# A new order for the last input chunk of a decode-and-prefill layer on eight cores

## The edit

The last chunk's matmuls now come in the order recurrence input, values, recurrence gates, keys, queries, gate branch. The recurrence of the last chunk is placed between the weight splits on ScalarE and VectorE instead of between the attention items. The loads of both caches and the stores of the convolution state are issued behind the recurrence input instead of behind the key loads; PSUM banks and waits follow the order.

```diff
@@ -371,6 +371,15 @@
                 load_vb(p)
             load_va(0)
             load_va(1)
+            e.wait_ge(xa_done, JT * NC)
+            for j in range(JT):
+                e.dma_start(ks[:, j, 0:CACHED], a["cache_k"][:, j]).then_inc(smp_loaded, 16)
+            e.wait_ge(xa_out, NC)
+            e.dma_start(o["p_conv_a"], xe[:, :, C:C + HA]).then_inc(conv_stored, 16)
+            e.dma_start(o["s_conv_a"], xe[:, :, XW:XW + HA]).then_inc(conv_stored, 16)
+            for i in range(JT):
+                part = slice(2 * i, min(2 * i + 2, CACHED // P))
+                e.dma_start(vs[:, part], a["cache_v"][:, part]).then_inc(smp_loaded, 16)
             e.wait_ge(v_done, 2 * LAST + 3)
             for n in range(RAW):
                 load_s(n)
@@ -378,6 +387,8 @@
             e.dma_start(o["v"][0:P], vd[1][:]).then_inc(out_stored, 16)
             e.dma_start(o["v"][P:C], vd[2][:]).then_inc(out_stored, 16)
             e.dma_start(o["v"][C:C + SS], vnew[0:SS]).then_inc(out_stored, 16)
+            for n in range(RAW, N_OWN - 1):
+                load_s(n)
 
             e.wait_ge(k_done, 2 * NC)
             e.wait_ge(k_stored, 16 * LAST)
@@ -388,35 +399,25 @@
                 e.dma_start(kf2[:, i], a["k_all"][c, :, :, lo:lo + P]).then_inc(keys_loaded, 16)
             for c in range(FAR3):
                 e.dma_start(kf3[:, c], a["k_all"][c]).then_inc(keys_loaded, 16)
-            for n in range(RAW, N_OWN):
-                load_s(n)
+            load_s(N_OWN - 1)
 
             e.wait_ge(roped, 2 * NC + 2)
-            load_va(2)
             for i in range(2):
                 e.dma_start(msk[i][:, DENSE + N2:KEYS], a["mask_far"]).then_inc(msk_far_loaded, 16)
-            e.wait_ge(xa_done, JT * NC)
-            for j in range(JT):
-                e.dma_start(ks[:, j, 0:CACHED], a["cache_k"][:, j]).then_inc(smp_loaded, 16)
-            e.wait_ge(xa_out, NC)
-            e.dma_start(o["p_conv_a"], xe[:, :, C:C + HA]).then_inc(conv_stored, 16)
-            e.dma_start(o["s_conv_a"], xe[:, :, XW:XW + HA]).then_inc(conv_stored, 16)
+            load_va(2)
             for n in range(AT_OUT, AT_OUT + RAW):
                 load_s(n)
-            for i in range(JT):
-                part = slice(2 * i, min(2 * i + 2, CACHED // P))
-                e.dma_start(vs[:, part], a["cache_v"][:, part]).then_inc(smp_loaded, 16)
             for p in range(3, STEP3 + 1):
                 load_vb(p)
                 if p == 4:
                     load_va(3)
+                if p == 5:
+                    e.wait_ge(ya_done, 3)
+                    e.dma_start(x1[:], a["x_own"]).then_inc(x1_loaded, 16)
+                    e.dma_start(o["lru_h"], h_out[:]).then_inc(stored, 16)
                 if p == 12:
                     e.dma_start(o["k"], kd[:, :, NEAR:]).then_inc(stored, 16)
                     e.dma_start(o["k_smp"], ks_new[:]).then_inc(stored, 16)
-                if p == 13:
-                    e.wait_ge(ya_done, 3)
-                    e.dma_start(x1[:], a["x_own"]).then_inc(x1_loaded, 16)
-                    e.dma_start(o["lru_h"], h_out[:]).then_inc(stored, 16)
             e.wait_ge(masked, STEP3 - 1)
             e.dma_start(msk[0][:, 0:HALO_KEYS], a["mask_halo"]).then_inc(msk_loaded[0], 16)
             e.wait_ge(masked, STEP3)
@@ -480,7 +481,7 @@
                 if c:
                     e.wait_ge(h_done, 4 * c)
                 for j in range(JT):
-                    src = ps[:, 4 + j, 0:XW] if c == LAST else ps[:, 2 + j // 2, C * (j % 2):C * (j % 2) + C]
+                    src = ps[:, j, 0:XW] if c == LAST else ps[:, 2 + j // 2, C * (j % 2):C * (j % 2) + C]
                     e.activation(r_[:, j, 0:xcols(c)], src, ACT.Sigmoid, bias=lru_v[:, 0, j:j + 1]).then_inc(sig_r, 1)
 
             def gates_i(c):
@@ -521,8 +522,8 @@
                     e.wait_ge(zeroed, 1)
                 e.wait_ge(xa_done, JT * (c + 1))
                 if c == LAST:
-                    e.activation(xe[:, :, XW - SS + HA:], ps[:, 4:4 + JT, SMP], ACT.Copy)
-                e.activation(xe[:, :, HA:HA + C], ps[:, 4:4 + JT, OWN] if c == LAST else ps[:, 0:JT, 0:C], ACT.Copy).then_inc(xa_out, 1)
+                    e.activation(xe[:, :, XW - SS + HA:], ps[:, 0:JT, SMP], ACT.Copy)
+                e.activation(xe[:, :, HA:HA + C], ps[:, 0:JT, OWN] if c == LAST else ps[:, 0:JT, 0:C], ACT.Copy).then_inc(xa_out, 1)
 
             def tap0(c):
                 e.wait_ge(xa_out, c + 1)
@@ -545,7 +546,7 @@
                 e.wait_ge(*done)
                 if m:
                     e.wait_ge(roped, m)
-                b = (m % 2) * 2 + (4 if m < 2 * NC else 0)
+                b = (m % 2) * 2 + (0 if m // 2 == LAST else 4)
                 e.activation(raw[:, :, 0:n], ps[:, b:b + 2, 0:n], ACT.Identity, scale=scale).then_inc(raw_out, 1)
 
             def take_v(c, m):
@@ -553,7 +554,7 @@
                 if c == LAST:
                     if m == 2:
                         e.wait_ge(v_stored[0], 16 * LAST)
-                    src, dst = ((ps[:, 6], vd[1][:]), (ps[:, 7], vd[2][:]), (ps[0:SS, 2], vnew[0:SS]))[m]
+                    src, dst = ((ps[:, 6], vd[1][:]), (ps[:, 7], vd[2][:]), (ps[0:SS, 5], vnew[0:SS]))[m]
                 else:
                     if c:
                         e.wait_ge(v_stored[m], 16 * c)
@@ -617,31 +618,34 @@
             gates_i(LAST - 1)
             rate(LAST - 1)
             decay(LAST - 1)
+            root_of_u(LAST - 1)
+            take_xa(LAST)
+            tap0(LAST)
             take_v(LAST, 0)
-            root_of_u(LAST - 1)
             take_v(LAST, 1)
+            split_xc(LAST)
             take_v(LAST, 2)
+            gates_r(LAST)
+            split_s(0)
+            gates_i(LAST)
+            split_s(1)
+            rate(LAST)
+            decay(LAST)
+            split_s(2)
             take_pair(2 * LAST, W, (k_done, 2 * LAST + 1), 1.0)
-            split_s(0)
-            split_s(1)
+            root_of_u(LAST)
             take_pair(2 * LAST + 1, W, (k_done, 2 * LAST + 2), 1.0)
-            split_s(2)
             split_s(3)
             take_pair(2 * NC, W, (s_done, 2), -SCALE)
             split_s(4)
             split_s(5)
             take_pair(2 * NC + 1, W, (s_done, 4), -SCALE)
             split_s(6)
-            take_xa(LAST)
-            tap0(LAST)
-            split_s(7)
-            split_xc(LAST)
             for j in range(JT):
                 e.wait_ge(s_done, JT + j + 1)
                 e.activation(gl[:, j], ps[:, j, 0:W], ACT.Gelu_apprx_tanh).then_inc(gelu_done, 1)
-            gates_r(LAST)
-            gates_i(LAST)
-            rate(LAST)
+                if j == 0:
+                    split_s(7)
 
             def probs(p):
                 e.wait_ge(masked, p + 1)
@@ -682,11 +686,7 @@
                 if 0 <= i - 2 < TILES:
                     take_yb(i - 2)
 
-                if i == 2:
-                    decay(LAST)
-                if i == 6:
-                    root_of_u(LAST)
-                if i == 10:
+                if i == 3:
                     e.wait_ge(ya_done, 3)
                     e.activation(y_hi[:, 0:JT], ya[:], ACT.Copy).then_inc(yhi_done, 1)
                 if i == STEP3 + 1:
@@ -978,21 +978,26 @@
             input_scale(LAST - 1)
             scan_inputs(LAST - 1)
             scan(LAST - 1)
-            keys(LAST, 0)
+            conv(LAST)
+            e.wait_ge(xch_done, NC)
+            e.tensor_tensor(xc_lo[:], xc[:], xc_hi[:].bitcast(F32), ALU.subtract).then_inc(xcl_done, 1)
             split_s(0)
             split_s(1)
+            split_s(2)
+            keys(LAST, 0)
+            rest_of_one(LAST)
+            gated_input(LAST)
+            input_scale(LAST)
             keys(LAST, 1)
-            split_s(2)
             split_s(3)
+            scan_inputs(LAST)
+            scan(LAST)
+            split_s(4)
             queries(0)
-            split_s(4)
             split_s(5)
+            split_s(6)
             queries(1)
-            split_s(6)
-            conv(LAST)
             split_s(7)
-            e.wait_ge(xch_done, NC)
-            e.tensor_tensor(xc_lo[:], xc[:], xc_hi[:].bitcast(F32), ALU.subtract).then_inc(xcl_done, 1)
 
             def mask(p):
                 e.wait_ge(scored, p + 1)
@@ -1046,25 +1051,15 @@
                 if 0 <= i - 2 < TILES:
                     take_yb(i - 2)
 
-                if i == 3:
-                    rest_of_one(LAST)
-                if i == 4:
-                    gated_input(LAST)
-                if i == 5:
-                    input_scale(LAST)
-                if i == 7:
-                    scan_inputs(LAST)
-                if i == 8:
-                    scan(LAST)
                 if i - 1 in EARLY_SPLITS:
                     split_s(AT_OUT + EARLY_SPLITS.index(i - 1))
-                if i == 9:
+                if i == 0:
                     e.wait_ge(gelu_done, JT)
                     e.wait_ge(h_carried, NC)
```

(50 more changed lines are left out.)

## The computation

```python
h = rmsnorm(x, p['g_mix'])
z = h @ p['w_in']
xa, ga, q, k, v = jnp.split(z, [D_LRU, 2 * D_LRU, 2 * D_LRU + D_ATT, 2 * D_LRU + 2 * D_ATT], axis=-1)
xa_c = causal_dwconv(jnp.concatenate([conv_a_hist, xa], axis=1), p['conv_a_w'], p['conv_a_b'])
# rg_lru:
r = jax.nn.sigmoid(block_diag(xa_c, w_r, b_r))
gi = jax.nn.sigmoid(block_diag(xa_c, w_i, b_i))
log_a = -LRU_C * r * jax.nn.softplus(-lam)
a = jnp.exp(log_a)
u = jnp.sqrt(-jnp.expm1(2.0 * log_a)) * (gi * xa_c)       # then h_t = a_t * h_(t-1) + u_t
ya = hs * jax.nn.gelu(ga)
q, k = partial_rope(q, pos), partial_rope(k, pos)
yb = attend(q, k, v)          # patterns (128, 1), (512, 4), (2048, 16), with the cache for the sample rows
x = x + jnp.concatenate([ya, yb], axis=-1) @ p['w_out']
h = rmsnorm(x, p['g_ffn'])
x = x + (jax.nn.gelu(causal_dwconv3(h @ p['w_ffn_gate'])) * (h @ p['w_ffn_up'])) @ p['w_ffn_down']
```

## The kernel as it stood

| what | value |
|---|---|
| time, median of 3 runs | 691.28 us (686.73 to 691.92) |
| profiled execution's own time | 690.61 us |
| span of its slowest core (core 1) | 688.8 us |
| spans of the eight cores | 676.9 to 688.8 us |
| busy share of TensorE / VectorE / ScalarE / GpSimd | 93% / 69% / 55% / 20% |
| TensorE busy, 340 to 360 us | 20.0 of 20 us |
| TensorE busy, 370 to 375 us | 0.71 of 5 us |
| granted TensorE clock, 375 to 380 and 380 to 385 us | 0.56 and 0.75 |
| granted TensorE clock, 390 to 410 us | 0.83 |
| DMA busy share, 380 to 385 us | 1.00 (282 GB/s) |

### One profiled run, no edit

One profiled execution on the slowest core, in us unless ns is written; L12 is line 12 of the kernel. 1 busy time (PEld: TensorE's weight loads), 2 busy tenths in 40 slices (PEclk: granted clock), 3 DMA queues, 4 the chain that ended last, 5 costly groups with the idle time before them and its releaser, 6 DMA issues. The chain is left out here.

```text
span 688.8 us, 13642 instructions; the slowest of 8 cores (676.9 to 688.8 us)
## 1 busy us (share of the span) xinstructions
PE 637.3 (93%) x5573; PEld 592.9 (86%) x5573; DVE 473.1 (69%) x754; ACT 381.5 (55%) x650; POOL 134.4 (20%) x200
## 2 busy tenths in 40 slices
PE   0899999999999999999996889999999999999994
PEld 0788989889898989877994666799999999999994
DVE  4859695969789595963781368487777777774432
ACT  4564937465575737472156477576555555554430
POOL 1451010202010010201010132023333333311121
PEclk9999999999999999999999799999999999999998
DMA  7560303040301304045959624455565655547511
GB/s 200 167 178 28 112 1 138 1 139 1 114 25 28 112 0 141 0 130 177 256 137 125 203 63 137 152 188 178 186 184 180 179 177 175 182 153 236 180 44 62
DMA packets 39446, 87.27 MB, mean 127 GB/s; under 512 B 7300, under 2 KB 19076, under 8 KB 39128
## 3 DMA queue, kind: packets, MB, share of 16 engines
q1 hardware_dynamic: 39384, 86.40, 42.0%
HBM read 76.84 MB, written 9.54 MB: 125 GB/s over the span
## 5 line engine op out<-in xcount | busy, mean ns | idle before, releaser
L1275 PE MATMUL ps<-h_hi,w_hi 128*128 128x256 f32 (+1 forms) x512 | 148.3, 290 | 12.6 <-DVE h_lo L794 6.3
L1275 PE MATMUL ps<-h_hi,s_hi 128*128 128x262 f32 x512 | 146.7, 286 | 2.4 <-DVE s_lo L806 2.4
L1277 PE MATMUL ps<-h_hi,w_lo 128*128 128x256 f32 (+1 forms) x512 | 146.1, 285 | 0.0
L1276 PE MATMUL ps<-h_lo,w_hi 128*128 128x256 f32 (+1 forms) x512 | 145.9, 285 | 0.0
L1277 PE MATMUL ps<-h_hi,s_lo 128*128 128x262 f32 x512 | 145.4, 284 | 0.0
L1276 PE MATMUL ps<-h_lo,s_hi 128*128 128x262 f32 x512 | 145.3, 284 | 0.0
L806 DVE TENSOR_TENSOR s_lo<-w_raw,s_hi 128x1024 fp32r<-128x1024 f32 x88 | 107.8, 1229 | 30.5 <-ACT s_hi L476 30.4
L476 ACT ACTIVATE s_hi<-w_raw 128x1024 fp32r<-128x1024 f32 x88 | 92.3, 1051 | 45.6 <-PE ps L1277 30.6
L1275 PEld LDWEIGHTS ps<-h_hi,w_hi 128*128 128x128 f32 x512 | 98.5, 192 | 16.1 <-DVE h_lo L794 7.3
L1276 PEld LDWEIGHTS ps<-h_lo,w_hi 128*128 128x128 f32 x512 | 99.3, 194 | 0.0
L1275 PEld LDWEIGHTS ps<-h_hi,s_hi 128*128 128x128 f32 x512 | 96.7, 189 | 2.8 <-issue 2.8
(11 more groups left out here) (185 smaller groups left out, 1195.8 us busy)
## 6 DMA issues: line engine op xcount, KB each, us to landing
w_raw<-in_w SPq DMA_DIRECT2D x100, 512.0 KB, 4.2
xT<-in_x_past SPq DMA_DIRECT2D x6, 1024.0 KB, 6.7
keys_of_window<-rot SPq DMA_DIRECT2D x7, 512.0 KB, 4.7
values_of_window<-vst SPq DMA_DIRECT2D x14, 256.0 KB, 5.0
vb<-values_of_window SPq DMA_DIRECT2D x17, 160.0 KB, 3.4
kf<-keys_of_window SPq DMA_DIRECT2D x5, 512.0 KB, 9.6
rope<-in_rope_past SPq DMA_DIRECT2D x7, 256.0 KB, 5.2
ks<-in_cache_k SPq DMA_DIRECT2D x4, 448.0 KB, 12.9
```

The lines of the kernel that those rows point to most:

```text
L1275: e.matmul(out, st_hi, mv_hi, start=first, stop=False)
L1276: e.matmul(out, st_hi, mv_lo, start=False, stop=False)
L1277: return e.matmul(out, st_lo, mv_hi, start=False, stop=last)
```

## Measured

New time over old: 1.0069, so slower.

| | before | changed |
|---|---|---|
| time, median of 19 runs | 690.85 us | 695.09 us |
| ratio to before, 95% interval | | 1.0069 [1.0043, 1.0094] |
| profiled execution's own time | 690.61 us | 695.09 us |
| span of its slowest core | 688.8 us (core 1) | 693.3 us (core 4) |
| core 4, last chunk's start to the first attention mask: TensorE busy, granted clock | 66.5 of 68.7 us, 1.00 | 73.9 of 89.3 us, 0.90 |

In some executions the four cores of one half of the chip (0 to 3 or 4 to 7) show a lower granted clock and take some per cent longer, whatever the kernel; ratios and milestones leave such cores and executions out.

A forecast was written before the change was run, and what follows sets the result against it. TensorE bounds the last chunk, waits bound the attention's first half. About 14 us off the attention minus 5 to 8 us of stalls ahead nets 9, less by the higher figure: 682 us predicted, range 672 to 691.

The forecast's parts named there:

- when that chain starts: Before the attention: the keys' last addition waits for the last key matmul, estimated at 341 us, and VectorE stands there in order.
- the stalls ahead of the attention: Between keys and attention: TensorE's stalls put at 5 to 8 us, given back from the attention's gain.
- a VectorE chain of 29 us: Behind the keys' last addition: recurrence, scan, rotations, additions and five splits, about 27 us, 29 with hand-overs, against 24 on TensorE.
- the 9.48 us wait of the second mask: Attention start: second item's mask held 9.48 us by the convolution state's store, queued behind the key cache; mask 10.2 us after first.
- the gap and the clock behind it: Early attention: the second mask's gap and the clock falling to 0.56 behind it, most of about 14 us gained.
- the 4 us for filling the pipeline: Attention: an estimated 4 us added to fifteen items at 2.98 us, making 49 us.
- the 63.3 us to start from: Attention before the change: sixteenth mask at 430.4 us, 63.3 us after the first.
- The prediction's rival on the other side: Last five weight tiles: VectorE's queue delays each 3 us, clock falls, 20 lost for 14 won, 698 us; slower over 1%: 0.09.

## Looking back

### Why the prediction was wrong

It forecast 682 us with a range of 672 to 691; the changed kernel took 695.09 us, 0.69% more than before [0.43%, 0.94%]. It had put 0.58 on faster by over 1% and 0.33 on what came, within 1%; the direction was wrong. Below, a core's times count from its own start of the last chunk; a split is the pair of passes (copy on ScalarE, subtraction on VectorE) that prepares one 512 KB weight tile for TensorE; the first mask is the start of the attention.

**The main cause of the loss: recurrence work in the chain between the keys and the last weight split.** The first mask came 19.4 us later than before (88.8 instead of 69.4, medians of eight cores), and the attention gave back 15.3. This work is the largest single part of those 19.4 us. With only the rest of the recurrence (three elementwise passes, root, scan input, scan, gelu product) put back between the attention items, the chain on VectorE from the third split to the last fell from 32.5 to 24.2 us, TensorE's waits for splits from 13.5 to 16.2 us down to 6.1 to 8.5 (eight cores), and the first mask came 9.5 us earlier (88.8 to 79.3), while the attention grew by 4.7 us (44.1 to 48.8). The ratio to the kernel before went from 1.0069 [1.0043, 1.0094] to 1.0021 [0.9997, 1.0045]: about two thirds of the loss. The two intervals, from two occasions, just touch, so the milestones are what carries it. The same work costs half as much between the attention items, where VectorE had idle time (busy 26.1 of 43.6 us on one core of the changed kernel), as between splits, where TensorE waits for what stands behind it. Moving one split ahead of the recurrence didn't help: the wait of 9.0 us for the fourth tile became one of 10.3 us for the fifth, and the ratio stayed at 1.0062 [1.0043, 1.0081].

**The step of the prediction that failed: when that chain starts.** The prediction had this work in its sum, and at its right size. It put the stalls ahead of the attention at "5 to 8 us" (the first mask came 19.4 us later), from a VectorE chain of 29 us against 24 us of matmuls for the weight tiles, and let that chain begin when the key products end, at 341 us. The length was right: from the end of the first keys' addition (354.9 us on the profiled core) to the end of the last split (383.3) it took 28.4 us. The start was not: the keys' addition began at 354.2, 13 us after the assumed 341. ScalarE waited 10.9 us for the first streamed weights (first copy at 341.7), and its copy of the first key product stood behind three weight copies and the gate work (350.7). With the cache loads issued late again the first weight copy came 6.9 us earlier and the rest of the chain followed it unchanged, so about half of the 13 us is the queue; the other half follows from ScalarE's order and from the later issue of the weights, and no run separates these. On that core TensorE idled 15.4 us ahead of the first mask instead of 2.2 on the same core before, and its busy time grew from 66.5 to 73.9 us while the granted clock fell from 1.00 to 0.90; the slower matmuls behind the gaps had no term in the sum.

**The attention's gain: the number came out, most of the mechanism didn't.** The prediction took the 9.48 us wait of the second mask for the store of the convolution state as what held the attention up, and put the gain at about 14 us, "mostly the gap and the clock behind it"; measured were 15.3 us (59.4 to 44.1). But in the kernel before only four of the eight cores have that wait (cores 1, 2, 5 and 7), and the third mask comes 11.3 to 11.4 us after the first on all eight. Core 4 of the kernel before, where the second mask doesn't wait for the store:

```profile
361.74 0.74 DVE L1009 CUSTOM_DVE_ANT_0 pm<-ps,msk 128x560 f32<-128x560 f32 x1 [4.69 <-PE ps L1371]
...
365.40 0.74 DVE L1009 CUSTOM_DVE_ANT_0 pm<-ps,msk 128x560 f32<-128x560 f32 x1 [2.92 <-PE ps L1371]
...
373.13 0.74 DVE L1009 CUSTOM_DVE_ANT_0 pm<-ps,msk 128x560 f32<-128x560 f32 x1 [1.50 <-PE ps L1371]
```

What both kinds of core share is a wait of TensorE for the first exponential on ScalarE, which stands there behind the recurrence gates; on the core that the prediction looked at it is

```profile
PE ps L1424 <- ACT pm L649: 4.6, 2, 4.4
```

and core 4 has the same 4.6 us. The change moved the gates out of the way as well, and the third mask came 4.3 us after the first. Most of the gain hangs on two other parts of the change: with the recurrence put back the attention grew by 4.2 us, with the cache loads put back by 6.0, and with both, the stores still early, it took 56.4 us, nearly the 59.4 of before (cores 0 to 3). The size was luck in part: the 4 us for filling the pipeline did not show (the second mask came 0.95 us after the first, and the fifteen intervals took 43.6 us on the profiled core, at a pace of 2.99 each from the fifth on), while the 63.3 us to start from were those of the longest of the eight cores.

**The second cause of the loss: the transfers moved ahead of the streamed weights.** The prediction counted them as a gain only. With the 3.7 MB of cache loads put back, the first weight copy came 6.9 us earlier and the first mask too, but the attention grew by 6.0 us, and the halo mask came only 3.0 us earlier. With only the two 6 KB stores of the convolution state moved behind four weight loads the copy came 6.1 us earlier, the first mask 4.4 us and the halo mask 6.5 us, nearly as much as with the recurrence put back (7.0 on the same cores). So by the end of the attention the two causes are close in size, as far as one execution on four cores can tell. What either set of transfers does to the time by itself stays open; those kernels had no run of the changed kernel beside them.

**The clock.** The prediction's rival on the other side had the last five tiles delayed by 3 us each with the clock falling in the gaps, 20 us lost for 14 won, 698 us. It was close to the event: 19.4 us lost for 15.3 won. TensorE waited for splits six times on the profiled core, 15.3 us in all, 9.0 in one of them, with a granted clock of 0.50 (the lower of its two levels, 1.2 GHz) behind that one: 17 matmuls in 4 us where 35 fit at 1.00. It deserved more than the tail of the chances. The clock's loss in the attention was saved, as forecast (0.92 before and 1.00 after on core 4, first mask to halo mask), and came back in the stretch ahead (1.00 before, 0.90 after).

On the queue, the Trainium skill, "DMA: Bandwidth & Descriptors", section "Queues, rings and completion order", says that on each DMA engine descriptors are consumed in ring order. The trace is in line with it: weights issued 14.4 us before their first use stood behind cache loads that TensorE first read 94 us later (435.6 us), and with the cache loads issued late again the weights were used 4.3 to 6.5 us after their issue on cores 0 to 3. The place of an issue in the program acts as a priority here.

### What to carry to other kernels

- Work moved out of a loop should go where its engine is idle and nothing behind it is waited for. Busy shares don't show that; the line of the next split or eviction behind it, and who waits for that, does. Here the recurrence cost 9.5 us between the splits and 4.7 between the attention items.
- A chain's length is half of an estimate; ask also when its first link can start, which may be a load that stands behind earlier transfers in one queue.
- When moving the one split that is waited for only moves the wait to the next, the limit is the chain's total; what helped here was taking work out.
- Before a wait is taken for the limit, see whether the other cores have it. Here half of them didn't, and their third mask came at the same time.

### What the runs showed that was not expected

Two stores of 6 KB each took 18.3 and 19.5 us from issue to landing on core 4 of the changed kernel, and 9.8 to 22.1 us on the eight cores. With the cache loads issued late and the stores left where they were, they landed in 3.8 to 8.6 us. So most of the long time is what stood around them in the queue. The cache loads gain as well when the stores are moved behind four weight loads: the 512 KB ones landed in 8.6 to 9.7 instead of 12.1 to 20.6 us on cores 0 to 3. While both were in flight, core 4 shows the DMA engines at a busy share of 1.05 with 36 GB/s and of 1.06 with 43 GB/s in two 4 us stretches; from 336 to 340 us a share of 1.01 moved 277 GB/s. The stores alone don't fill the engines: without the cache loads core 1 shows a share of 0.19 from 306 to 310 us. Why the two together are so slow stays open.

The source runs of the stores are three elements, 12 bytes, long. The Trainium skill, "DMA: Bandwidth & Descriptors", section "Specifications", gives at least 512 B per transfer for full rate and says that below it the engine reads, modifies and writes. That 6 KB took at least 3.8 us agrees with a low rate; how much each run costs was not measured by itself.
